# Crosswise quadrants for half of the units of a blockwise triangular inverse

### What does this kernel compute?

```python
def rwkv7_step(state, inp):
    r_t, w_t, k_t, v_t, neg_kk_t, kka_t = inp
    sa = jnp.einsum('bhvk,bhk->bhv', state, neg_kk_t)
    state = (state * w_t[:, :, None, :]
             + sa[..., None] * kka_t[:, :, None, :]
             + v_t[..., None] * k_t[:, :, None, :])
    return state, jnp.einsum('bhvk,bhk->bhv', state, r_t)
```

### Which lines change?

For units 8-15 both products of each level go through `crossed`: rows 0-63 of TensorE with columns 64-127, and rows 64-127 with columns 0-63. The matmuls of units u (paired) and 8+u (crossed) alternate. The results of the crossed ones lie in the other half of the partitions, so their copy to Wk on ScalarE and their add to X on VectorE are each made in two halves of 64 partitions. A level has one start wait for both batches in place of two. `turn` and `s5_out` (two of them cut in two) now stand between the two products of a level or after the second. The copy of Mx and the scaling of rk go from VectorE to ScalarE, and `phase_on(1)` from level 1 to just ahead of the masks on VectorE.

```diff
+        def crossed(out, lhsT, rhs):
+
+            for h in range(2):
+                a, o = slice(h * CH, (h + 1) * CH), slice((1 - h) * CH, (2 - h) * CH)
+                last = mm(out[o], lhsT[a], rhs[a], True, True)
             return last
...
+                for b in range(2):
+                    act.wait_ge(s["scores_done"], 3 + b)
+                    A(Mx[:, 8 * b:8 * b + 8, :], banks[SCORE_BANK[1] + b].rearrange("p (u t) -> p u t", t=CH), ACT.Copy).then_inc(s["scalar_copied"], 1)
+                act.wait_ge(s["scaled"], 3)
+                for i in range(FT):
+                    last = A(rk[:, i, :], rk[:, i, :], ACT.Copy, scale=prm("r_k")[:, i:i + 1])
+                last.then_inc(s["rk_ready"], 1)
                 for lev in range(LEVELS):
-                    for b in range(2):
-                        act.wait_ge(s["w_done"], 2 * lev + b + 1)
-                        A(Wk[:, 8 * b:8 * b + 8, :], banks[4 + b].rearrange("p (u t) -> p u t", t=CH), ACT.Copy).then_inc(s["w_copied"], 1)
+                    act.wait_ge(s["w_done"], 2 * lev + 1)
+                    A(Wk[:, 0:8, :], banks[4].rearrange("p (u t) -> p u t", t=CH), ACT.Copy).then_inc(s["scalar_copied"], 1)
+                    act.wait_ge(s["w_done"], 2 * lev + 2)
+                    for a, o in ((slice(0, CH), slice(CH, P)), (slice(CH, P), slice(0, CH))):
+                        last = A(Wk[a, 8:16, :], banks[5][o].rearrange("p (u t) -> p u t", t=CH), ACT.Copy)
+                    last.then_inc(s["scalar_copied"], 1)
...
                 phase_off(0)
                 phase_on(0)
                 phase_off(1)
+                phase_on(1)
...
-                for m, (dst, mask) in enumerate(((X, C_SU1), (Mx, None), (KA, C_SU), (RB, C_UI), (RK, C_UI))):
+                for m, dst, mask in ((0, X, C_SU1), (2, KA, C_SU), (3, RB, C_UI), (4, RK, C_UI)):
...
-                        if m == 1:
-
-                            V.tensor_copy(d, src).then_inc(s["scores_copied"], 1)
-                        elif m == 0:
+                        if m == 0:
                             link(tt(d, src, col(mask), ALU.mult))
                             link(tt(d, d, eye, ALU.add))
                             turn_x(b).then_inc(s["scores_copied"], 1)
                         else:
                             tt(d, src, col(mask), ALU.mult).then_inc(s["scores_copied"], 1)
-                    if m == 0:
-                        for i in range(FT):
-                            last = ts(rk[:, i, :], rk[:, i, :], prm("r_k")[:, i:i + 1], None, ALU.mult)
-                        last.then_inc(s["rk_ready"], 1)
-                    if m == 1:
-                        dve.wait_ge(s["scores_copied"], 4)
+                    if m == 2:
+                        dve.wait_ge(s["scalar_copied"], 2)
                         for b in range(2):
                             level_mask(0, b)
...
                         dve.wait_ge(s["xy_done"], 2 * lev + b + 1)
-                        d = X[:, 8 * b:8 * b + 8, :]
-                        tt(d, d, banks[6 + b].rearrange("p (u t) -> p u t", t=CH), ALU.add).then_inc(s["xy_ready"], 1)
-                        if lev < LEVELS - 1:
+                        added = banks[6 + b].rearrange("p (u t) -> p u t", t=CH)
+                        if b:
+                            for a, o in ((slice(0, CH), slice(CH, P)), (slice(CH, P), slice(0, CH))):
+                                last = tt(X[a, 8:16, :], X[a, 8:16, :], added[o], ALU.add)
+                        else:
+                            last = tt(X[:, 0:8, :], X[:, 0:8, :], added, ALU.add)
+                        last.then_inc(s["xy_ready"], 1)
+                    if lev < LEVELS - 1:
+                        for b in range(2):
                             dve.wait_ge(s["xy_ready"], 2 * lev + b + 1)
                             turn_x(b).then_inc(s["y_turned"], 1)
                     if lev == 0:
                         value_and_bonus()
-                    if lev == 1:
-                        phase_on(1)
                     if lev:
                         s5_y(lev - 1)
...
-                    for r in range(SUB):
+                    s5_lags(g, (0, 1) if part == 0 else range(SUB))
+
+                def s5_lags(g, lags):
+
+                    bank = banks[2 + g % 2]
+                    for r in lags:
                         for m in range(2):
                             for i in range(4):
                                 j = 4 * g + i
                                 last = mm(bank[32 * i:32 * i + 32, r * NK + 1:(r + 1) * NK], opad[m][:, r, j, :],
                                           hs[g // 2][m][:, j % 8, 0:NK - 1], False, r == SUB - 1 and m == 1)
-                    last.then_inc(s["s5_out_done"], 1)
+                    if SUB - 1 in lags:
+                        last.then_inc(s["s5_out_done"], 1)
...
-                        if m >= 3:
-                            pe.wait_ge(s["scores_copied"], 2 * m - 6 + b + 1)
+                        if m == 3:
+                            pe.wait_ge(s["scores_copied"], b + 1)
+                        if m == 4:
+                            pe.wait_ge(s["scalar_copied"], b + 1)
                         bank = banks[SCORE_BANK[m] + b]
                         for u in range(8 * b, 8 * b + 8):
                             last = pair(bank[:, (u % 8) * CH:(u % 8 + 1) * CH], fm(l, u), fm(r, u))
                         last.then_inc(s["scores_done"], 1)
                 pe.wait_ge(s["rk_ready"], 1)
-                pe.wait_ge(s["scores_copied"], 6)
+                pe.wait_ge(s["scores_copied"], 4)
                 head_sums(rk, 0).then_inc(s["rk_summed"], 1)
...
                 for lev in range(LEVELS):
-                    for b in range(2):
-                        if lev == 0:
-                            pe.wait_ge(s["scores_copied"], 8)
-                        else:
-                            pe.wait_ge(s["xy_ready"], 2 * lev - 2 + b + 1)
-                        pe.wait_ge(s["mo_ready"], 2 * lev + b + 1)
-                        for u in range(8 * b, 8 * b + 8):
-                            last = pair(banks[4 + b][:, (u % 8) * CH:(u % 8 + 1) * CH], MO[:, u, :], X[:, u, :])
-                        last.then_inc(s["w_done"], 1)
-                    for b in range(2):
-                        pe.wait_ge(s["w_copied"], 2 * lev + b + 1)
-                        if lev == 0:
-                            pe.wait_ge(s["scores_copied"], 10)
-                        if lev:
-                            pe.wait_ge(s["y_turned"], 2 * lev - 2 + b + 1)
-                        for u in range(8 * b, 8 * b + 8):
-                            last = pair(banks[6 + b][:, (u % 8) * CH:(u % 8 + 1) * CH], Y[:, u, :], Wk[:, u, :])
-                        last.then_inc(s["xy_done"], 1)
-                    if 1 <= lev <= 3:
+                    if lev == 0:
+                        pe.wait_ge(s["scores_copied"], 6)
+                    else:
+                        pe.wait_ge(s["xy_ready"], 2 * lev)
+                    pe.wait_ge(s["mo_ready"], 2 * lev + 2)
+                    for u in range(8):
+                        o = slice(u * CH, (u + 1) * CH)
+                        low = pair(banks[4][:, o], MO[:, u, :], X[:, u, :])
+                        high = crossed(banks[5][:, o], MO[:, 8 + u, :], X[:, 8 + u, :])
+                    low.then_inc(s["w_done"], 1)
+                    high.then_inc(s["w_done"], 1)
+                    if lev == 0:
+                        s5_out(0, 0)
+                    elif lev < LEVELS - 1:
                         turn(lev - 1)
-                    if lev < FT:
+                    else:
+                        s5_out(FT - 1, 1)
+                    pe.wait_ge(s["scalar_copied"], 2 * lev + 4)
+                    if lev == 0:
+                        pe.wait_ge(s["scores_copied"], 8)
+                    else:
+                        pe.wait_ge(s["y_turned"], 2 * lev)
+                    for u in range(8):
+                        o = slice(u * CH, (u + 1) * CH)
+                        low = pair(banks[6][:, o], Y[:, u, :], Wk[:, u, :])
+                        high = crossed(banks[7][:, o], Y[:, 8 + u, :], Wk[:, 8 + u, :])
+                    low.then_inc(s["xy_done"], 1)
+                    high.then_inc(s["xy_done"], 1)
+                    if lev == 0:
+                        s5_out(0, 1)
+                    elif lev < 3:
                         s5_out(lev)
+                    elif lev == 3:
+                        s5_out(FT - 1, 0)
```

More of the change, by code:

```diff
@@ L229, in layer @@
             "rk_summed", "bonus_ready", "scores_done", "scores_copied", "turn_done", "turned", "y_turned",
-            "w_done", "w_copied", "xy_done", "xy_ready", "mo_ready",
+            "w_done", "scalar_copied", "xy_done", "xy_ready", "mo_ready",
             "u0_done", "u0_ready", "u_done", "u_ready", "state_done", "state_ready", "y_done", "y_copied",
@@ L261, in pair @@
```

(10 more changed lines are left out.)

### What did one profiled run look like?

One profiled execution on the slowest core, in us unless ns is written; L12 is line 12 of the kernel. 1 busy time (PEld: TensorE's weight loads), 2 busy tenths in 40 slices (PEclk: granted clock), 3 DMA queues, 4 the chain that ended last, 5 costly groups with the idle time before them and its releaser, 6 DMA issues.

```text
span 1156.4 us, 16362 instructions
## 1 busy us (share of the span) xinstructions
PE 1106.0 (96%) x7033; PEld 488.9 (42%) x7033; DVE 358.6 (31%) x750; ACT 184.1 (16%) x313; POOL 5.8 (1%) x11
## 2 busy tenths in 40 slices
PE   9999999999999999999899989998999899999997
PEld 8888974433333333333233333333333333333334
DVE  8988745322222222222222222222221221211223
ACT  7761322200000000000000000000000000101022
POOL 0100000000000000000000000000000000000000
PEclk9999999999999999999999999999999999999999
DMA  9202397999999999999999999999999999999970
GB/s 363 105 2 80 91 372 324 358 407 426 426 421 428 426 436 424 439 427 429 428 438 428 430 428 436 431 427 429 437 430 430 428 435 432 423 428 426 428 302 37
DMA packets 33456, 430.64 MB, mean 372 GB/s; under 512 B 4608, under 2 KB 6016, under 8 KB 14208
## 3 DMA queue, kind: packets, MB, share of 16 engines
q1 hardware_dynamic: 33216, 429.40, 88.2%
q0 software_dynamic: 192, 0.52, 0.1%
HBM read 428.86 MB, written 1.05 MB: 372 GB/s over the span
## 4 chain that ended last, share of the span: by engine, by line
PE 66%; DMA 27%; DVE 5%; issue 1%; ACT 0%; SPq 0%; DVEq 0%; ACTq 0%
PE bank L1381 51%; DMA arena<-in_exp_w_up 26%; PE bank L255 12%; PE bank L1450 1%; PE bank L1768 1%; DVE arena L673 1%; PE bank L1764 1%; DMA arena<-in_xT 0%; DVE arena L804 0%; DVE arena L726 0%; DVE arena L727 0%; DVE arena L729 0%; DVE arena L724 0%; DVE arena L798 0%; DVE arena L664 0%
## 5 line engine op out<-in xcount | busy, mean ns | idle before, releaser
L1381 PE MATMUL bank<-arena 128*64 128x512 f32 (+3 forms) x3157 | 718.9, 599 | 34.3 <-DMA arena<-in_exp_w_up 27.3
L1381 PEld LDWEIGHTS bank<-arena 128*64 128x64 f32 (+2 forms) x3157 | 234.7, 140 | 479.4 <-issue 430.2
L255 PE MATMUL bank<-arena 64*64 64x64 f32 (+10 forms) x2098 | 167.2, 265 | 6.1 <-issue 3.4
L255 PEld LDWEIGHTS bank<-arena 64*64 64x64 f32 (+3 forms) x2098 | 133.7, 146 | 34.7 <-issue 19.1
L1630 ACT ACTIVATE cc<-arena 128x512 f32<-128x512 f32 x32 | 20.2, 630 | 476.8 <-DVE arena L1676 476.8
L1421 DVE TENSOR_TENSOR arena<-bank,par 128x512 f32<-128x512 f32 (+1 forms) x33 | 22.2, 676 | 220.3 <-PE bank L1450 218.8
L1381 PE MATMUL bank<-arena,s5p 128*64 128x512 f32 (+2 forms) x392 | 88.4, 535 | 0.1
L1681 DVE TENSOR_SCALAR rec<-bank 128x512 f32<-128x512 f32 x32 | 22.1, 692 | 204.4 <-PE bank L1381 204.4
L1676 DVE TENSOR_SCALAR arena<-bank 128x512 f32<-128x512 f32 x32 | 22.1, 692 | 162.7 <-PE bank L1381 162.7
L1381 PE MATMUL bank<-arena,coef 64*128 64x512 f32 x256 | 64.7, 615 | 0.8 <-DVE arena L1691 0.8
L1636 ACT ACTIVATE coef<-bank 128x256 f32<-128x256 f32 x32 | 12.3, 384 | 285.2 <-PE bank L1764 285.2
(11 more groups left out here) (295 smaller groups left out, 460.7 us busy)
## 6 DMA issues: line engine op xcount, KB each, us to landing
arena<-in_exp_w_up SPq DMA_DIRECT2D x33, 2048.0 KB, 22.3
arena<-in_exp_w_down SPq DMA_DIRECT2D x31, 2048.0 KB, 27.6
arena<-in_exp_w_gate SPq DMA_DIRECT2D x15, 4096.0 KB, 28.8
arena<-in_exp_w_down SPq DMA_DIRECT2D x15, 4096.0 KB, 30.3
arena<-in_exp_w_up SPq DMA_DIRECT2D x15, 4096.0 KB, 30.4
arena<-in_exp_w_gate SPq DMA_DIRECT2D x29, 2048.0 KB, 23.1
arena<-in_w_in SPq DMA_DIRECT2D x8, 1024.0 KB, 16.7
arena<-in_exp_w_gate SPq DMA_DIRECT2D x16, 512.0 KB, 9.4
```

The lines of the kernel that those rows point to most:

```text
L255: return nc.tensor.matmul(out, lhsT, rhs, start=start, stop=stop, skip_group_check=True)
L1381: return nc.tensor.matmul(out, lhsT, rhs, start=start, stop=stop, skip_group_check=True)
```

### How fast was the old version?

| what | before |
|---|---|
| time, median of three | 1157.8 us |
| profiled execution: time / span | 1158.19 / 1156.4 us |
| TensorE busy, share of span | 1106.0 us, 96% |
| VectorE / ScalarE busy | 358.6 us, 31% / 184.1 us, 16% |
| TensorE busy in 96 to 108.5 us (scores) | 11.91 of 12.50 us |
| TensorE / VectorE / ScalarE busy in 108.5 to 144.5 us (levels) | 35.20 / 28.16 / 10.84 of 36.00 us |
| DMA share in 108.5 to 144.5 / 144.5 to 213 / 213 to 400 us | 0.37 / 0.88 / 1.00 |
| one copy of W (L557, ScalarE, 128x512) | 0.60 us |
| one add to X (L899, VectorE, 128x512) | 0.65 to 0.69 us |
| one transpose of X (L855, VectorE, 128x512) | 0.71 us |
| chain that ended last, by line | L1381 51%, DMA of exp_w_up 26%, L255 12% |

### What happened to the run time?

The edit hardly moved the run time (+0.45%).

The changed kernel takes 1163.44 us (median of 11 runs), beside 1158.94 us for the kernel before in the same runs: a ratio of 1.0045 with a 95% interval of 1.0031 to 1.0059. It is 4.5 us slower.

A forecast was written before the change was run, and what follows sets the result against it. TensorE was taken to bound the levels; up to 9 us saved by crossing was eaten by extra copies, adds and waits, putting the last add at 144.3 against 144.4 us, hence 1157.5 us, range 1153.5 to 1164.

The forecast's parts named there:

- a different way of getting slower: Levels: crossed quadrants sharing rows or columns don't overlap, products stay 2.0 us, walk ends 7.7 us later, about 1165; slower 0.24.
- the wait was priced as idle time alone: Level 1: first turn, ahead of the second product, needs the bonus (1.6 + 1.3 us on VectorE); about 3 us idle.
- the later price I put on the clock: Fill experiment's forecast, not the prediction's: clock falling to 0.50 costs the turn and level 1's second product about 3.2 us.
- a product of 64 instructions at 1.1 us: Levels: with four quadrants together a product falls from about 2.0 to 1.1 us; ten products save up to 9 us.
- All four quadrants do run together: Levels: the condition for the gain; if all four quadrants overlap, ten products save up to 9 us.
- The start of level 0: Ahead of the levels: phase-on's 6.4 us on VectorE starts at 93.8, mostly paid back; level 0 about 0.6 us later.
- the waits of level 0 and 4 behind adds: Levels 0 and 4: S5 halves too short for what they cover, leaving waits of 1.6 and 2.0 us.
- the one behind the copies of level 4: Level 4: S5 half too short for what it covers, leaving a wait of 1.1 us.
- behind level 3: Level 3: S5 half too short for what it covers, leaving a wait of 0.7 us.
- the copies of level 0: Level 0: S5 half too short for what it covers, leaving a wait of 0.5 us.
- A shift in the levels: Levels to kernel end: chunk steps wait for the last add and DMA stays full, so a shift arrives nearly whole.
- The rival that the third copy and third add are what costs: Levels: experiments' rival B, no chance given; the prediction charged each level a third copy (0.6 us) and add (0.65 us).

The follow-up runs named there:

- the one with both undone: Changed kernel with first turn and level 1's S5 output exchanged and units 8-15 uncrossed, copy and add whole: 1159.95 us, ratio 1.0017 to the kernel before.

### Why was the prediction wrong?

The prediction was 1157.5 us, no change, with a range of 1153.5 to 1164; the measured time was 1163.44 us, 4.5 us slower than the kernel before and at the range's upper edge. The sum gave a last add at 144.3 us, and it came at 149.2. That the range still held the time is luck: the edge had been set for a different way of getting slower.

**The main cause.** The changed order puts the first turn, which needs the bonus, between the two products of level 1, where the bonus isn't ready. TensorE stands idle 2.82 us, the granted clock falls from 1.00 to 0.50, and the work behind the wait runs at that level until about 125 us. With this turn put back behind the second product, and nothing else changed, the kernel took 1158.85 us, a ratio of 1.0006 (0.9995 to 1.0016) to the kernel before, and the last add came at 145.1 us instead of 149.2.

**The step that failed: the wait was priced as idle time alone.** The prediction found it and gave it about 3 us (measured 2.82), but left the clock at full speed behind it. The turn took 3.27 us (119.78 to 123.05) instead of 2.02, and with the second product about 2.3 us were lost. With the wait filled by throw-away matmuls the clock stayed at 1.00, level 1's adds began 1.95 us sooner, and the kernel took 1161.66 us, 1.8 us less than the changed one (the intervals of the two overlap). That fill says too that the later price I put on the clock, 3.2 us, was too large: 1.8 us reached the last add.

**A second term mis-sized: a product of 64 instructions at 1.1 us.** Where nothing interrupts it, it takes 1.16 us. In levels 2 and 3 the second products stopped in the middle. The changed kernel's timeline, the second products of levels 2 and 3 with the first add behind each, and the uninterrupted one of level 4:

```profile
130.55 0.97 PE L255 MATMUL bank<-arena 64*64 64x64 f32 x49
...
132.30 4.24 PE L255 MATMUL bank<-arena 64*64 64x64 f32 x151 [0.79 <-issue]
...
132.79 0.69 DVE L914 TENSOR_TENSOR arena<-arena,bank 128x512 f32<-128x512 f32 x1 [2.50 <-PE bank L255]
...
138.45 0.81 PE L255 MATMUL bank<-arena 64*64 64x64 f32 x39
...
140.07 2.54 PE L255 MATMUL bank<-arena 64*64 64x64 f32 x65 [0.82 <-issue]
140.69 0.69 DVE L914 TENSOR_TENSOR arena<-arena,bank 128x512 f32<-128x512 f32 x1 [2.78 <-PE bank L255]
...
145.92 1.16 PE L255 MATMUL bank<-arena 64*64 64x64 f32 x64 [0.97 <-ACT arena L573]
```

From 130.55 to 132.79 are 2.24 us for one product; level 3's took as long (138.45 to 140.69). Against 1.1 us each, the two are 2.3 us more than was counted. Clock and stops together, 2.3 + 2.3 us, are most of the 4.9 us between the forecast add and the measured one; the rest I leave unassigned. The same product, uncrossed, had no stop and took 2.0 us. The cause of the stops isn't shown: no semaphore is named. Within the levels they came only in the crossed kernels, but a fast pace isn't needed for one: the kernel before had a stop of 0.59 us of "issue" at 103.02 us, among products at 31 ns an instruction.

**What held.** All four quadrants do run together: the busy time of the 64x64 matmuls in and around the levels was 23.8 us against 30.2 in the same kernel without crossing. The start of level 0 came 0.64 us later (forecast 0.6), the wait for the bonus 2.82 us (about 3), the waits of level 0 and 4 behind adds 1.6 and 2.2 us (1.6 and 2.0), the one behind the copies of level 4 0.97 us (1.1). Two others came out smaller: 0.24 us behind level 3 (0.7), and none behind the copies of level 0 (0.5). A shift in the levels reached the end nearly whole: 4.8 us at the last add, 4.1 at the last matmuls ahead of the experts, 4.9 at their start, 4.5 in the medians.

**The rivals.** The prediction's way to the slow side was crossed quadrants that don't overlap. They did overlap; the slowdown came another way. The rival that the third copy and third add are what costs fell as well: with crossing taken out in the changed order the kernel took 1162.58 us (ratio 1.0041, 1.0026 to 1.0056), no better than can be measured. Most of what the quadrants give doesn't reach the last add. With the turn behind the second product, crossing made the 64x64 matmuls busy 7.2 us less (23.5 against 30.7 in 98 to 150 us) and the last add 1.8 us earlier. The third copies and adds and the stops stand against the rest; their shares weren't measured apart.

### What carries over to other kernels?

When work is moved to fill a gap on TensorE, look up what it waits for: a filler whose input comes later than the gap turns into the wait. Price a new idle stretch like this one (2.82 us) twice, once as idle time and once as the work behind it at half the clock, here about 2.3 us more; the 2.0 us in the kernel without crossing cost the idle time alone. Packing a small product into more quadrants shortens it alone; when a copy, an add and a transpose stand between two products, their time isn't shortened with it, and here splitting them by partitions made them longer.

### What did the runs show of the hardware that was not expected?

- An idle stretch of 2.82 us lowered the granted clock to 0.50 for about 5 us of work. One of 2.0 us, in the kernel without crossing, left it at 1.00, as did those of 1.62 us.
- The length of one stretch doesn't settle it. The kernel before stood idle for 2.1 of the 3 us from 144 to 147 us at 1.00. In the changed kernel the waits of level 4, 0.97 and 2.19 us with 1.16 us of work between them, were followed by a fall.
- The fall can come later again. After the waits of level 4 the clock was 0.50 in 150 to 152 us in the changed kernel, 0.50 in all of 147 to 153 us with the wait filled, 0.75 there with the turn put back, and 1.00 in both kernels without crossing. The filled kernel lost part of its gain there: 1.8 us ahead at the last add, it was 0.4 us ahead at the second chunk step (158.75 against 159.13 us).
- Another fall stood just ahead of the experts, in three of the six kernels: the changed one, the one without crossing and the one with both undone. The kernel before, the one with the wait filled and the one with the turn put back stayed at 1.00. The same 12 matmuls, in the kernel before and in the changed one, and the changed kernel's window (columns as in the windows of TensorE above):

```profile
206.33 1.58 PE L1381 MATMUL bank<-con 128*128 128x128 f32 x12
...
210.57 2.91 PE L1419 MATMUL bank<-con 128*128 128x128 f32 x12
...
210.00:213.00 3.00, 3.00 (x17) 0.54 1.04 437
```

  It moved the start of the experts by about 1 us in these executions, and nothing here shows why it came in some kernels and not in others. So differences of about 1 us behind the levels, read from one execution each, are not to be laid on the levels.
- Four quadrants at work took 64 instructions in 1.16 us, 18 ns for each (about 1.1 us had been forecast), against 31 ns for two. The Trainium skill (page "TensorE: Matmul & The Clock Gate", section "Wait — 56ns, not 53.3ns?") has start-to-start never below about 25 ns. The trace differs, and it decides: for instructions on different tiles 18 ns are seen here.
- A copy or an add on 64 partitions took as long as on 128 (0.60 and 0.69 us for 512 elements a partition), so that halving by partitions doubles the time.
